# The scan's turned rows of x and B: from TensorE and ScalarE to transposing DMAs

**Profile.** How to read it: one execution, slowest core, us unless ns; L and a number is a source line. 1 busy time by engine, 2 the same in 40 slices (tenths; PEclk the granted TensorE clock), 3 DMA queues, 4 the chain that set the end, 5 groups by cost and what they waited for, 6 DMA issues and landing times.

```text
span 926.6 us, 18452 instructions; the slowest of 8 cores (911.9 to 926.6 us)
## 1 busy us (share of the span) xinstructions
PE 857.0 (92%) x6430; PEld 463.0 (50%) x6430; DVE 573.2 (62%) x977; ACT 493.0 (53%) x857; POOL 160.0 (17%) x194
## 2 busy tenths in 40 slices
...
DMA packets 106197, 96.32 MB, mean 104 GB/s; under 512 B 9938, under 2 KB 87794, under 8 KB 106108
## 3 DMA queue, kind: packets, MB, share of 16 engines
q0 software_dynamic: 55584, 43.95, 35.5%
q1 hardware_dynamic: 50524, 51.20, 18.3%
...
## 4 chain that ended last, share of the span: by engine, by line
PE 77%; DMA 10%; ACT 4%; issue 4%; DVE 4%; SPq 1%; POOL 0%; DVEq 0%; ACTq 0%; POOLq 0%
PE pp L814 24%; PE pp L1228 13%; PE pp L975 11%; PE pp L1041 6%; DMA ring<-w_in 3%; PE pp L1219 2%; PE pp L1137 2%; PE pp L987 1%; PE pp L1003 1%; PE pp L909 1%; PE pp L941 1%; DMA mix<-x_p 1%; DMA mix<-st_ssm 1%; DMA o_ssm_s<-ar 1%; DMA o_ssm_s<-mix 1%
## 5 line engine op out<-in xcount | busy, mean ns | idle before, releaser
L814 PE MATMUL pp<-hn,ring 128*128 128x512 bf16 (+1 forms) x1120 | 232.0, 360 | 15.8 <-DMA ring<-w_in 10.1
L814 PEld LDWEIGHTS pp<-hn,ring 128*128 128x128 bf16 x1120 | 97.4, 99 | 121.4 <-issue 26.3
L975 PE MATMUL pp<-hn,ring 128*128 128x512 bf16 (+1 forms) x640 | 132.7, 345 | 0.0
L1422 DVE SCALAR_TENSOR_TENSOR mix<-pp,ar,mix 128x509 f32<-128x509 f32 (+1 forms) x144 | 97.2, 739 | 26.2 <-ACT mix L1934 25.9
L1228 PE MATMUL pp<-hn,mix 128*128 128x512 bf16 (+1 forms) x420 | 96.1, 380 | 0.0
L1788 DVE TENSOR_TENSOR ar<-pp,ar 128x512 f32<-128x512 f32 (+1 forms) x34 | 23.2, 689 | 110.7 <-PE pp L1228 102.2
L644 POOL TENSOR_TENSOR ar<-ar 128x1 f32<-128x1 f32 (+1 forms) x53 | 33.9, 640 | 296.6 <-DVE ar L1795 133.8
L975 PEld LDWEIGHTS pp<-hn,ring 128*128 128x128 bf16 x640 | 52.5, 99 | 50.9 <-issue 1.9
L1228 PE MATMUL pp<-ring,mix 128*128 128x512 bf16 (+1 forms) x300 | 74.5, 398 | 3.6 <-DVE mix L1900 3.6
L1228 PEld LDWEIGHTS pp<-hn,mix 128*128 128x128 bf16 (+1 forms) x420 | 41.7, 99 | 49.8 <-issue 1.0
L1041 PE MATMUL pp<-ring,hn 128*128 128x512 bf16 (+1 forms) x272 | 60.6, 379 | 0.0
...
## 6 DMA issues: line engine op xcount, KB each, us to landing
ring<-w_in POOLq DMA_DIRECT2D x27, 512.0 KB, 7.9
ar<-x_p SPq DMA_DIRECT2D x20, 512.0 KB, 7.6
ar<-ck POOLq DMA_DIRECT2D x16, 512.0 KB, 5.8
ar<-cv POOLq DMA_DIRECT2D x16, 512.0 KB, 8.7
y_p<-ar SPq DMA_DIRECT2D x16, 512.0 KB, 6.9
mix<-x_p SPq DMA_DIRECT2D x12, 512.0 KB, 7.9
ar<-st_ssm SPq DMA_DIRECT2D x22, 256.0 KB, 7.6
o_ssm_s<-ar SPq DMA_DIRECT2D x22, 256.0 KB, 7.7
```

The lines of the kernel that those rows point to most:

```text
L814: ins = e.matmul(bank(b)[:, 0:n], w[:, k, (c % 2) * 128:(c % 2) * 128 + 128], hnT[:, k, lo:lo + n], start=k == 0, stop=k == 7)
L975: ins = e.matmul(bank(b)[:, 0:n], w[:, k, (c % 2) * 128:(c % 2) * 128 + 128], hnT[:, k, lo:lo + n], start=k == 0, stop=k == 7)
L1422: e.scalar_tensor_tensor(to, row[:, 0:509 + kk] if q == 0 else row[:, kk:kk + 509], cwc[:, c, 1 + kk:2 + kk], to, ALU.mult, ALU.add).then_ ...
```

**Starting point.**

- time, median of 3 runs: 937.11 us (927.43 to 942.91)
- the profiled execution: 928.09 us, span of the slowest core 926.6 us
- spans of the 8 cores: 911.9 to 926.6 us
- TensorE busy: 857.0 us, 92% of the span
- VectorE, ScalarE busy: 573.2 us (62%), 493.0 us (53%)
- chain that ended last: TensorE 77%, DMA 10%, ScalarE 4%, VectorE 4%, issue 4%
- DMA queues, share of 16 engines: GpSimd's 35.5%, SyncE's 18.3%
- scan stretch, 216 to 410 us: TensorE busy: 182.36 of 194.00 us, granted clock 0.97
- scan stretch: VectorE, ScalarE busy: 157.70 us, 134.37 us
- scan stretch: DMA share: 0.36

**Task.**

```python
def ssd_scan(x, dt, a, bm, cm, h0):          # chunks of 128 tokens, 16 of them; 2 groups of 8 heads
    ...
    xdt = x * dt[..., None]
    cb = jnp.einsum('bclgn,bcsgn->bclsg', cm, bm)
    y_diag = jnp.einsum('bclsg,bclsgk,bcsgkp->bclgkp', cb, decay, xdt)
    to_end = jnp.exp(acum[:, :, -1:] - acum)
    chunk_states = jnp.einsum('bclgn,bclgk,bclgkp->bcgkpn', bm, to_end, xdt)
    ...
    h_final, h_prev = lax.scan(step, h_init, (chunk_states, chunk_decay))
    y_off = jnp.einsum('bclgn,bcgkpn,bclgk->bclgkp', cm, h_prev, jnp.exp(acum))
    y = y_diag + y_off
```

**Modification.** TensorE's five turns and ScalarE's copy are gone. `xsbm` now holds a pair of steps (still two of them, and aligned to 32 bytes), and SyncE issues five DMAs with transposition for each pair, out of `mixT` and `bcT` in SBUF into `xsbm`, 128 partitions x 256 tokens each. They wait for the last readers of the pair two before. `front` keeps the product of B and C, and the bank is freed by ScalarE's `cb_rows` alone. The lists of the orders of all engines in the scan are new ones.

```diff
-    xsbm = [alloc(640, BF16) for i in range(2)]; xdtE = [alloc(512, BF16) for i in range(2)]
+    xdtE = [alloc(512, BF16) for i in range(2)]
     cbm = alloc(128, BF16)
+    top[0] = (top[0] + 31) // 32 * 32
+    xsbm = [alloc(2 * 640, BF16).rearrange("p (n c) -> p n c", n=2) for i in range(2)]
...
     SYNC_SCAN = pieces("""
-        kv.0 A.2 kv.1 kv.2 A.3 kv.3 A.4 kv.4 kv.5 kv.6 A.5 A.6 A.7 A.8 kv.7 A.9 A.10 A.11 A.12 A.13 A.14 A.15 gmlp ssm gm
+        kv.0 kv.1 A.2 kv.2 X.2 kv.3 A.3 X.3 A.4 X.4 kv.4 A.5 kv.5 kv.6 X.5 A.6 kv.7 X.6 A.7 X.7 A.8 X.8 A.9 X.9 A.10 X.10 A.11 X.11 A.12 X.12 A.13 X.13 A.14
+        X.14 A.15 X.15 gmlp ssm gm
         """)
...
+        def turned_rows(b):
+
+            g, t0 = b // 8, b % 8 * 256
+            sp.wait_ge(*(A.at("conv", "end", "act") if b % 8 == 7 else A.at("conv", 11, (b % 8 + 1) // 2, "act")))
+            if b < 2:
+                sp.wait_ge(*A.at("conv", "s", "act"))
+                sp.wait_ge(*D.at("dt", "toks"))
+                sp.wait_ge(*A.at("dt", "w"))
+            else:
+                sp.wait_ge(*P.at("ssd", 2 * b - 3, "yT"))
+                sp.wait_ge(*P.at("ssd", 2 * b - 3, "psn"))
+                sp.wait_ge(*D.at("ssd", 2 * b - 3, "xdtE"))
+            for c in range(5):
+                rows_ = mixT[:, g * 4 + c, t0:t0 + 256] if c < 4 else bcT[:, 2 * g, t0:t0 + 256]
+                e.dma_start_transpose(out=xsbm[b % 2][:, :, c * 128:(c + 1) * 128], in_=rows_).then_inc(*H.mark("xs%d" % (b % 2), b))
+
         exponent_operands(0)
+        turned_rows(0)
         exponent_operands(1)
+        turned_rows(1)
...
         def front(n):
...
-            b = take((4,), ("F", n), (A, ("ssd", n, "xsbm")), (A, ("ssd", n, "cbm")))
+            b = take((4,), ("F", n), (A, ("ssd", n, "cbm")))
             pe.wait_ge(*(A.at("conv", "end", "act") if i == 15 else A.at("conv", 11, (i + 1) // 4, "act")))
-            for c in range(4):
-                e.transpose(bank_bf(b)[:, c * 128:(c + 1) * 128], mixT[:, g * 4 + c, t0:t0 + 128], ident_b[:, :])
-            e.transpose(bank_bf(b)[:, 512:640], bcT[:, 2 * g, t0:t0 + 128], ident_b[:, :])
             e.matmul(bank(b)[:, 384:512], bcT[:, 2 * g, t0:t0 + 128], bcT[:, 2 * g + 1, t0:t0 + 128], start=True, stop=True).then_inc(*P.mark("ssd", n, "front"))
...
-                ins = e.matmul(y[hh * 64:(hh + 1) * 64, c * 128:(c + 1) * 128], xsbm[n % 2][:, h * 64:(h + 1) * 64], G2[:, :, h, :],
+                ins = e.matmul(y[hh * 64:(hh + 1) * 64, c * 128:(c + 1) * 128], xsbm[n // 2 % 2][:, n % 2, h * 64:(h + 1) * 64], G2[:, :, h, :],
...
-            dv.wait_ge(*A.at("ssd", n, "xsbm"))
+            dv.wait_ge(*H.at("xs%d" % (n // 2 % 2), n // 2))
...
-        def turned_rows(n):
-            ac.wait_ge(*P.at("ssd", n, "front"))
-            ac.wait_ge(*P.at("ssd", n - 2, "yT"))
-            ac.wait_ge(*P.at("ssd", n - 2, "psn"))
...
-            e.copy(xsbm[n % 2][:, :], bank_bf(ps.of("F", n))[:, 0:640]).then_inc(*A.mark("ssd", n, "xsbm"))
```

More of the change, by code:

```diff
@@ L346, in build @@
     PE_SCAN = pieces("""
[L347 to L362, removed]
@@ L363, in build @@
-        S.3.2 A.3.0.1 A.3.0.0 ga.7.3 T.3.1 gb.7.3 v.7 S.3.3 A.3.1.1 A.3.1.0 ga.7.2 T.3.2 gb.7.2 v.5 A.3.2.0 A.3.2.1 v.3 v.1 v.9 T.3.3 v.11 A.3.3.0 A.3.3.1
-        v.17 v.12 v.14 v.16 v.13 v.18 v.10 v.15 v.19 v.25 v.22 v.24 v.21 v.29 v.23 v.20 v.26 v.27 v.30 v.31 v.33 v.28 v.32
+        mka.1.1 mka.1.0 F.0 mkb.1.1 P.0 mkb.1.0 E.0 mka.0.1 P.1 z.3 kT.1 U.1 mkb.0.1 E.1 Y.0 F.1 mka.0.0 E.2 F.2 mkb.0.0 Y.1 P.2 z.4 kT.0 E.3 U.2 F.3 Y.2
+        P.3 E.4 U.3 qs.1.4 qs.0.4 qa.1.0 qa.0.2 F.4 qb.1.0 qb.0.2 Y.3 qa.1.3 E.5 U.4 qb.1.3 P.4 qa.1.1 Y.4 F.5 qb.1.1 P.5 mva.0.0 U.5 mva.0.1 mvb.0.0 Y.5
@@ new lines, in build @@
+        P.6 qa.0.3 E.6 mva.1.0 P.7 U.6 mvb.0.1 qa.0.0 F.6 E.7 qb.0.3 qb.0.0 Y.6 F.7 qa.1.2 mvb.1.0 P.8 U.7 E.8 mva.1.1 Y.7 F.8 qa.0.1 qb.1.2 P.9 U.8 mvb.1.1
+        E.9 qb.0.1 Y.8 F.9 qa.3.1 qs.3.4 U.9 E.10 F.10 qa.3.2 qb.3.1 P.10 Y.9 qb.3.2 E.11 U.10 F.11 qa.3.0 qs.2.4 Y.10 P.11 qb.3.0 U.11 E.12 F.12 qa.3.3
+        Y.11 qa.2.3 E.13 P.12 qa.2.0 U.12 qb.3.3 F.13 qa.2.2 Y.12 P.13 qa.2.1 U.13 E.14 F.14 qb.2.1 Y.13 qb.2.3 E.15 P.14 U.14 qb.2.0 F.15 qb.2.2 Y.14 P.15
+        E.16 U.15 F.16 Y.15 E.17 ga.0.0 N.0.0 gb.0.0 P.16 Y.16 ga.1.3 qa.5.1 F.17 U.17 gb.1.3 P.17 ga.1.2 E.18 gb.1.2 qs.7.4 F.18 Y.17 qb.5.1 P.18 S.0.0
@@ new lines, in build @@
+        E.19 qa.7.2 F.19 U.18 qa.4.2 P.19 qb.7.2 qb.4.2 S.0.1 Y.18 T.0.0 qa.4.3 F.20 E.20 U.19 qa.7.1 qb.4.3 qb.7.1 P.20 S.0.2 Y.19 P.21 qa.5.2 E.21 qa.6.0
+        U.20 qb.5.2 F.21 qb.6.0 Y.20 ga.1.1 F.22 E.22 ga.1.0 U.21 gb.1.1 gb.1.0 P.22 Y.21 A.0.0.0 E.23 P.23 qa.5.3 U.22 qb.5.3 A.0.0.1 Y.22 F.23 T.0.1
+        qa.6.1 F.24 U.23 E.24 qb.6.1 gs.4.4 S.0.3 P.24 Y.23 qa.4.1 F.25 qa.7.3 P.25 qb.4.1 U.24 E.25 qb.7.3 ga.0.3 Y.24 gb.0.3 F.26 qa.7.0 U.25 E.26 qb.7.0
+        P.26 Y.25 gs.3.4 ga.0.1 F.27 E.27 U.26 gb.0.1 P.27 qa.5.0 Y.26 qb.5.0 F.28 gs.5.4 U.27 E.28 qa.4.0 Y.27 qb.4.0 A.0.1.0 P.28 E.29 qs.4.4 U.28 B.0.0
@@ new lines, in build @@
+        P.29 Y.28 ga.0.2 E.30 gb.0.2 ga.3.0 F.29 gb.3.0 qa.6.2 U.29 P.30 qb.6.2 Y.29 qs.6.4 gs.0.4 E.31 A.0.1.1 U.30 F.30 T.0.2 qa.6.3 F.31 S.1.0 qb.6.3
+        P.31 Y.30 N.0.1 A.0.2.1 U.31 A.0.2.0 qs.5.4 Y.31 T.0.3 f.0 S.1.1 f.1 A.0.3.0 A.0.3.1 B.0.1 T.1.0 ga.3.3 ga.2.2 gb.3.3 gb.2.2 S.1.2 gs.1.4 A.1.0.1
+        J.0 ga.3.2 N.0.2 gb.3.2 ga.2.0 ga.2.3 gb.2.0 gb.2.3 A.1.0.0 B.0.2 ga.2.1 ga.3.1 N.0.3 gb.3.1 gb.2.1 T.1.1 gs.2.4 ga.5.0 S.1.3 gb.5.0 B.0.3 J.1
+        A.1.1.1 ga.4.0 A.1.1.0 N.1.0 T.1.2 gb.4.0 S.2.0 J.2 A.1.2.1 ga.4.1 A.1.2.0 gb.4.1 T.1.3 gs.6.4 v.8 B.1.0 gs.7.4 v.4 N.1.1 S.2.1 v.6 A.1.3.1 A.1.3.0
@@ new lines, in build @@
+        B.1.1 ga.5.1 N.1.2 gb.5.1 ga.5.2 T.2.0 gb.5.2 S.2.2 v.0 A.2.0.0 v.2 A.2.0.1 ga.4.3 B.1.2 gb.4.3 ga.4.2 T.2.1 gb.4.2 ga.5.3 S.2.3 gb.5.3 A.2.1.1
+        A.2.1.0 ga.7.1 T.2.2 gb.7.1 N.1.3 S.3.0 A.2.2.0 A.2.2.1 ga.6.0 ga.6.1 gb.6.0 T.2.3 ga.7.0 gb.6.1 S.3.1 gb.7.0 A.2.3.1 A.2.3.0 B.1.3 T.3.0 v.5 S.3.2
+        v.3 v.7 ga.6.2 A.3.0.0 A.3.0.1 gb.6.2 T.3.1 v.9 ga.7.2 S.3.3 gb.7.2 A.3.1.0 A.3.1.1 ga.6.3 ga.7.3 gb.6.3 gb.7.3 T.3.2 v.1 A.3.2.0 A.3.2.1 T.3.3 v.12
+        A.3.3.0 A.3.3.1 v.10 v.13 v.14 v.22 v.11 v.17 v.15 v.21 v.18 v.23 v.16 v.20 v.19 v.24 v.31 v.25 v.30 v.26 v.29 v.28 v.33 v.32 v.27
@@ L365, in build @@
         """)
     ACT_SCAN = pieces("""
-        X.0 K.0 G.0 X.1 mk.1.1 K.1 G.1 mk.1.0 H.1 G.2 kT.1 z.4 mk.0.0 z.3 H.2 K.2 X.2 G.3 mk.0.1 H.3 kT.0 K.3 G.4 q.1.4 q.0.4 X.3 q.1.3 H.4 q.0.3 K.4 X.4
-        q.0.2 q.1.0 H.5 q.0.1 q.1.2 X.5 K.5 G.5 H.6 mv.0.1 X.6 mv.0.0 K.6 mv.1.0 G.6 H.7 X.7 K.7 q.0.0 G.7 q.1.1 q.2.4 q.3.4 G.8 H.8 K.8 X.8 q.2.2 G.9 H.9
-        K.9 X.9 q.3.3 G.10 H.10 q.3.1 K.10 X.10 q.3.0 G.11 H.11 q.2.0 K.11 X.11 G.12 H.12 X.12 K.12 q.2.1 q.2.3 H.13 X.13 K.13 G.13 mv.1.1 q.3.2 H.14 X.14
@@ L371, in build @@
[L371 to L378, removed]
+        K.0 mk.1.1 H.1 G.0 mk.1.0 z.3 H.2 kT.1 G.1 K.1 mk.0.1 G.2 K.2 mk.0.0 z.4 kT.0 H.3 K.3 G.3 G.4 q.1.4 q.0.4 H.4 K.4 q.1.0 q.0.2 G.5 q.1.3 H.5 K.5
@@ new lines, in build @@
+        q.1.1 H.6 mv.0.0 H.7 G.6 H.8 K.6 mv.0.1 G.7 q.0.3 q.0.0 K.7 mv.1.0 G.8 H.9 K.8 q.1.2 H.10 G.9 mv.1.1 q.0.1 K.9 q.3.4 G.10 K.10 q.3.1 H.11 q.3.2 G.11
+        K.11 q.2.4 q.3.0 H.12 G.12 K.12 G.13 H.13 q.3.3 K.13 H.14 G.14 q.2.1 K.14 q.2.3 G.15 H.15 K.15 q.2.0 q.2.2 G.16 s.0.0 K.16 G.17 s.0.1 mg.0.0 H.17
+        K.17 mg.1.3 H.18 G.18 mg.1.2 K.18 q.7.4 q.5.1 H.19 G.19 K.19 e.0.0 H.20 q.7.2 q.4.2 t.0.0 e.0.1 K.20 G.20 q.4.3 q.7.1 H.21 e.0.2 G.21 q.5.2 K.21
+        q.6.0 H.22 K.22 G.22 mg.1.1 mg.1.0 H.23 G.23 q.5.3 H.24 K.23 t.0.1 K.24 G.24 q.6.1 mg.4.4 H.25 K.25 e.0.3 q.4.1 G.25 H.26 q.7.3 mg.0.3 K.26 G.26
@@ new lines, in build @@
+        q.7.0 H.27 mg.3.4 K.27 G.27 mg.0.1 H.28 q.5.0 mg.5.4 K.28 G.28 q.4.0 G.29 q.4.4 H.29 G.30 mg.0.2 H.30 K.29 mg.3.0 q.6.2 q.6.4 mg.0.4 G.31 K.30 H.31
+        t.0.2 K.31 q.6.3 e.1.0 s.0.2 q.5.4 t.0.3 f.0 f.1 e.1.1 t.1.0 mg.3.3 mg.2.2 mg.1.4 e.1.2 s.0.3 mg.3.2 mg.2.0 mg.2.3 s.1.0 mg.2.1 mg.3.1 t.1.1 mg.2.4
+        mg.5.0 e.1.3 s.1.1 mg.4.0 t.1.2 mg.4.1 e.2.0 t.1.3 mg.6.4 mg.7.4 v.8 v.4 s.1.2 v.6 e.2.1 mg.5.1 s.1.3 t.2.0 mg.5.2 e.2.2 v.0 v.2 mg.4.3 t.2.1 mg.4.2
+        mg.5.3 e.2.3 t.2.2 mg.7.1 e.3.0 t.2.3 mg.6.0 mg.6.1 mg.7.0 e.3.1 t.3.0 v.5 v.3 v.7 e.3.2 mg.6.2 t.3.1 v.9 mg.7.2 e.3.3 mg.6.3 mg.7.3 t.3.2 v.1 t.3.3
@@ L379, in build @@
+        v.12 v.10 v.13 v.14 v.11 v.22 v.17 v.15 v.18 v.21 v.23 v.16 v.20 v.19 v.24 v.31 v.25 v.30 v.26 v.29 v.28 v.33 v.32 v.27
         """)
     DVE_SCAN = pieces("""
-        D.0 mk.1.1 C.0 mk.1.0 D.1 Z.0 h.0 mk.0.0 C.1 d.1 U.1 h.1 Z.1 d.2 C.2 D.2 U.2 mk.0.1 h.2 Z.2 d.3 U.3 C.3 D.3 h.3 d.4 C.4 D.4 h.4 d.5 Z.3 U.4 D.5 Z.4
-        h.5 mv.0.1 C.5 U.5 mv.0.0 d.6 D.6 mv.1.0 Z.5 h.6 C.6 U.6 d.7 D.7 Z.6 C.7 h.7 U.7 d.8 C.8 D.8 Z.7 h.8 U.8 d.9 C.9 D.9 Z.8 h.9 U.9 d.10 C.10 D.10 Z.9
-        h.10 U.10 d.11 C.11 D.11 Z.10 h.11 U.11 d.12 D.12 C.12 Z.11 h.12 U.12 d.13 D.13 mv.1.1 Z.12 h.13 C.13 U.13 d.14 D.14 Z.13 C.14 h.14 U.14 d.15 C.15
@@ L385, in build @@
```

40 lines of the change are left out of this document (27 added, 13 removed).

**Estimate beforehand.** The prediction took TensorE to bound the scan, busy 182.4 us of its 194: 937 us less 9 us for the removed turns, nothing for copies, orders or DMAs, is 928, taken as 929 for a little waiting; range 914 to 972 us.

**After the run.** Run time went up by 3.6%.

The changed kernel took 965.01 us (median of 4 runs, 961.88 to 972.39) beside 934.86 us of the kernel before (4 runs, 927.43 to 942.91): ratio 1.0365, 95% interval 1.0282 to 1.0449. It is slower. In some executions the cores of one die run at a lower clock and take some per cent longer (972.39 us is one), and the ratios leave these out, so a ratio isn't the quotient of the two medians. The profiled cores spanned 948.2 to 964.0 us, at a mean granted clock of 0.943 to 0.965 of TensorE's full speed; before it was 911.9 to 926.6 us and 0.970 to 0.981.

A forecast was written before the change was run, and what follows sets the result against it.

The forecast's parts named there:

- they fit: Scan, SyncE's queue: a pair's five transposing DMAs, 320 KB, land in about 6 us and have about 11 us.
- the 6 us of the sum: Scan: time for a pair's 320 KB to land, at the rate of plain DMAs (512 KB in 6.8 us, 256 KB in 6.0).
- about one pair: Scan: a pair's buffers come free about one pair ahead of their use, leaving the five DMAs about 11 us.
- 9 us of TensorE given back: Scan, TensorE: five turns removed in each of 32 steps, 0.28 us for five, 9 us saved.
- zero for the orders: Scan, TensorE's other waits, about 11.6 us: the new orders may win or lose 1 or 2 us, counted as zero.
- VectorE waited 21.0 us, and I book nothing for it: Scan: VectorE's wait for ScalarE's 32 removed copies, booked as no gain since VectorE does not set the end.
- The rival: Scan: slower transposing DMAs; 4 us each gives about 1,055 us, 2.6 us about 945; slower by over 2%: 0.34.

**Why the prediction missed.**

The forecast was 929 us, range 914 to 972; measured were 965.01 us beside 934.86, ratio 1.0365. The time lies in the range, but on the other side of the kernel before: it was forecast as 8 us faster and came 30 us slower.

**The main cause.** The rows of a pair are there later than VectorE needs them. With the 70 DMAs behind the first two pairs left out, the ratio fell from 1.0365 to 0.9999. There are two buffers, one pair in each. A buffer becomes free 6.6 to 7.8 us ahead of its next use (two pairs of fourteen have 10 us), and its five transposing DMAs, issued one behind the other on SyncE's queue, take 7.6 to 8.0 us from release to use when nothing disturbs them, and 8.3 to 16.5 us in pairs 2 to 10, where weight loads or other DMAs of SyncE are in their way. In a kernel whose first ten DMAs start early (ratio 1.0213, below), leaving the later DMAs out gave 0.9821, so they cost 3.9%; a third buffer in the first seven pairs alone, with all 80 DMAs issued, gave 1.0036, nearly half of that. The rest is known by where it stands, and its cause stays open: the scan took 186.3 us with the third buffer and 170.6 us with the later DMAs left out, and 9.9 of these 15.7 us are in steps 14 to 31, where there was no third buffer.

**The second cause is the start,** worth 1.5%. The first ten DMAs wait for the convolved sample rows, which they don't need. Without that wait the kernel took 949.00 us beside 932.34, ratio 1.0213 in place of 1.0365. The prediction has no term for it. The old turns of a step needed 0.28 us of TensorE and 0.70 us of ScalarE once the sample rows were done; the new ones need ten DMAs in series, with six small ones between, and VectorE's new order puts a product with the second pair's rows ahead of the mask of step 0. The first output product moved from 215.2 to 241.7 us on the same core.

**The step that failed: "they fit".** The prediction took five DMAs of 64 KB by their bytes, about 6 us for 320 KB at the rate of the plain DMAs, against 11 us of lead. Both terms were mis-sized, the lead more. The five take 5 x 1.22 = 6.1 us to be issued, which is the 6 us of the sum by luck: it is the time in SyncE's queue, 1.22 to 1.25 us for each, and not that of plain DMAs of so many bytes. The landing of the last, about 2 us, comes on top, so the undisturbed way is 8 us. The lead was not "about one pair", 11 us, but 7: the buffer is freed by the output product three steps before the pair's first, and the new orders have `weighted` of a pair early in that pair. A word with "about" stood where two start times of the rows' users had to be subtracted. And nothing was booked for disturbance, which the first half shows: with the weight loads cut to an eighth, its steps 0 to 14 took 81.5 us in place of 93.3. Steps 14 to 31 took 99.6 us against 89.8 without the later DMAs. About 5 us of that are in one pair, whose DMAs SyncE began 5.5 us after its buffer was free; in the undisturbed pairs 12 to 14 the rows cost 0.3 to 1.0 us each. Why this half is slow was not isolated: leaving out the small loads (98.4 us) or most of the weight loads (97.9 us) changed it little, and no kernel had a third buffer there.

The Trainium skill, "VectorE: DVE Perf Modes", section on the three transpose paths, puts a turn of 128 x 128 at 390 ns on TensorE and 1309 ns by DMA. This case agrees on which is dearer. Its sizes are others, and the measurement decides: a turn took 0.22 us by itself and was worth 0.056 us of TensorE in a row of five (0.28 / 5), and a DMA of 128 x 256, twice the size, took 1.25 us of its queue and 2.4 us to land.

**"9 us of TensorE given back."** TensorE's turns cost 0.28 us a step as the timeline said. But with the old orders, leaving them and the copies out in all but the first two steps changed nothing (ratio 0.9992, scan 190.2 against 190.3 us), although TensorE's busy time fell by 10 us, to 846.6. TensorE's busy share of the stretch, 182 of 194 us, did not mean that each of its instructions was on the path. That the product behind the turns waits for other engines anyway is the likely reason, and not shown by a run of its own. With the new orders, no later DMAs and no wait for the sample rows the gain is 1.8%, 17 to 20 us, twice what was booked. The prediction counted zero for the orders; the runs show only what orders and removal do together.

**"VectorE waited 21.0 us, and I book nothing for it."** Right in its size: 19.9 us of it are one wait at the start of the scan, which stays when the later copies go.

**The rival** was a transposing DMA that is slower than the plain ones. It named the right place, and at 2.6 us for each DMA it gave about 945 us (its own terms add up to 942: 937 + 14 - 9). The issue took half of 2.6 us, and the lead was shorter than it assumed.

**The clock** was not in the sum. With TensorE idle for up to 10.5 us at a time its granted clock fell to 0.60 to 0.75 in windows of the scan's start. TensorE was busy 858.5 us in the changed kernel and 846.6 us in the old one without its later turns. Part of these 12 us may be slower work at the lower clock, but no run separates it: with the late start and the later DMAs left out TensorE idled at the start as well, and was busy 845.4 us.
